# Recurrence with wider merged inverse products, D and Y made in one product, and the scan's step moved inside each level

## What was changed

The W products and their buffer are gone. A_zk @ v is now summed into the same PSUM place as z @ state, inside the scan; where the output is wanted, z and r lie side by side in memory, so that one product with the state gives both D (in one half of the partitions) and r @ state (in the other). D is moved by VectorE for one half of the partitions and by ScalarE for the other. X, its transpose and H lie in one buffer XX of four blocks per head, so that in levels 2 to 4 one product of 64x128 by 128 columns replaces two of 64x64 by 64; two of its four blocks are used. The H products all go to one bank and use two quadrants from level 2 on. The move after levels 2 to 4 is split, ScalarE taking the lower 64 partitions and VectorE the upper 64, and after level 1 VectorE takes one of the parts. The scan's piece is now taken between the two pieces of the solve. The layout of zr in the preparation follows, and one instruction there becomes two.

```diff
...
+    def kind_of(self, name, k, first, n):
+
+        at = self.used[name][0] + first * 4 * CHUNK + (1 - k) * CHUNK
+        return bass.AP(self.tensor, at, [[self.size, P], [4 * CHUNK, n], [(1 + 2 * k) * CHUNK, 2], [1, CHUNK]])
...
     done = object()
     while True:
         ended = next(solve, done) is done
-        ended = next(solve, done) is done and ended
         if scan is not None:
             ended = next(scan, done) is done and ended
+        ended = next(solve, done) is done and ended
         if ended:
...
-        self.XT = [ar.take(f"XTX{i}", 2, 2, 4, CHUNK) for i in range(2)]
+        self.XX = [ar.take(f"XX{i}", 2, 4, 4, CHUNK) for i in range(2)]
...
+    def index(self, s, d, h):
+        return 2 * self.tile(s)[d] + h
+
+    def kinds(self, s, d, a, f, h):
+
+        both = self.zr[d][self.rows(a), f, self.index(s, d, h)].rearrange("p (k t) -> p k t", k=2)
+        return both if h else both[:, ::-1]
+
+    def first_kind(self, s, d, a, f, h):
+        return self.zr[d][self.rows(a), f, self.index(s, d, h), (1 - h) * CHUNK:(2 - h) * CHUNK]
...
     def level_products(self, pe, s, lv, d):
-        XT, N, nc = self.XT[s % 2], self.N, self.nc
+        XX, N, nc = self.XX[s % 2], self.N, self.nc
         if lv == 1:
...
+        for hd in range(4):
             for h in range(2):
-                for g in range(2 if order[1] else 1):
-                    hd = order[g][i]
-                    to = self.rows(h ^ g)
-                    last = nc.tensor.matmul(self.pr.bank[2 * d + g][to, i * CHUNK:(i + 1) * CHUNK], N[self.rows(h), lv % 2, 4 * d + hd],
-                                            XT[self.rows(h), d, 1, self.slot_of(lv, 1, hd)], start=True, stop=True)
+                to = self.rows(h if lv == 1 else 1 - h)
+                last = nc.tensor.matmul(self.pr.bank[2 * d][to, hd * CHUNK:(hd + 1) * CHUNK], N[self.rows(h), lv % 2, 4 * d + hd],
+                                        XX[self.rows(h), d, hd, 3], start=True, stop=True)
...
     def inverse_products(self, pe, s, lv, d):
-        XT, H, nc = self.XT[s % 2], self.H, self.nc
+        XX, nc, bank = self.XX[s % 2], self.nc, self.pr.bank
         pe.wait_ge(self.hm.sem, self.hm.at(self.level(s, lv, d)))
         if lv == 1:
             pe.wait_ge(self.seeded.sem, self.seeded.at(s + 1))
             if d == 0:
                 pe.wait_ge(self.bkmoved.sem, self.bkmoved.at(2 * s + 2))
-        order = self.BANKED[lv]
-        made = order[0] + order[1]
-        if lv < 5:
-            for i in range(len(order[0])):
-                for h in range(2):
-                    for g in range(2 if order[1] else 1):
-                        hd = order[g][i]
-                        r, at = self.rows(h ^ g), 2 * P + i * CHUNK
-                        nc.tensor.matmul(self.pr.bank[2 * d + g][self.rows(h), at:at + CHUNK], XT[r, d, 0, self.slot_of(lv, 0, hd)], H[r, d, made.index(hd)],
-                                         start=True, stop=True)
-        for i in range(2):
+        for hd in range(4):
             for h in range(2):
-                for g in range(2):
-                    hd = self.TURNED[lv][g][i]
-                    r, to, at = self.rows(h ^ self.SWAPPED[lv][hd]), self.rows(h ^ self.SWAPPED[lv + 1][hd]), P + i * CHUNK
-                    last = nc.tensor.matmul(self.pr.bank[2 * d + g][to, at:at + CHUNK], H[r, d, made.index(hd)], XT[r, d, 0, self.slot_of(lv, 0, hd)],
-                                            start=True, stop=True)
+                here, there, col = self.rows(h), self.rows(1 - h), slice(hd * CHUNK, (hd + 1) * CHUNK)
+                if lv == 1:
+                    H, XT = XX[here, d, hd, 1], XX[here, d, hd, 2]
+                    nc.tensor.matmul(bank[2 * d][here, RW_WIDTH + hd * CHUNK:RW_WIDTH + (hd + 1) * CHUNK], XT, H, start=True, stop=True)
+                    last = nc.tensor.matmul(bank[2 * d + 1][there, col], H, XT, start=True, stop=True)
+                elif lv < 5:
+                    both = XX[there, d, hd, h:h + 2].rearrange("p q t -> p (q t)")
+                    last = nc.tensor.matmul(bank[2 * d + h][:, hd * P:(hd + 1) * P], both, both, start=True, stop=True)
+                else:
+                    last = nc.tensor.matmul(bank[2 * d + 1][there, col], XX[there, d, hd, 1], XX[there, d, hd, 2 * h], start=True, stop=True)
...
-        pe.wait_ge(self.xcut.sem, self.xcut.at(s + 1))
-        for d in range(2):
-            for f in range(2):
-                for h in range(2):
-                    for a in range(2):
-                        hd, at = 2 * f + a, RW_WIDTH + self.half(d, h) * P + f * CHUNK
-                        last = nc.tensor.matmul(B[2 + a][rows[h ^ a], at:at + CHUNK], A[rows[h], 4 * d + hd, 2],
-                                                self.vtok[rows[h], self.tile(s)[d], hd * HD:(hd + 1) * HD], start=True, stop=True)
-        last.then_inc(self.wsum.sem, 1)
...
+                nc.vector.tensor_tensor(XX[:, d, :, 1], self.four(B[2 * d][:, 0:RW_WIDTH]), eye, ALU.add).then_inc(self.hm.sem, 1)
             yield
+            if lv < 5:
+                for d in range(2):
+                    dve.wait_ge(self.xs.sem, self.xs.at(self.level(s, lv, d)))
+                    if lv == 1:
+                        dst = XX[:, d, :, 0::2].rearrange("p j q t -> p q j t")
+                        last = nc.vector.tensor_copy(dst, self.four(B[2 * d + 1][:, 0:RW_WIDTH]).unsqueeze(1).to_broadcast([P, 2, 4, CHUNK]))
+                    else:
+                        src = self.pr.psum_pair(self.rows(1), 2 * d * GROUP, (2 * d + 1) * GROUP, 4, P, CHUNK)
+                        last = nc.vector.tensor_copy(XX[self.rows(1), d, :, 0::3].rearrange("p j q t -> p q j t"), src)
+                    last.then_inc(self.xv.sem, 1)
...
-        act.wait_ge(self.wsum.sem, self.wsum.at(s + 1))
-        for a in range(2):
-            nc.scalar.activation(self.W[s % 2][:, :, a], B[2 + a][:, RW_WIDTH:2 * RW_WIDTH].rearrange("p (c n) -> p c n", c=2), ACT.Copy).then_inc(self.wmoved.sem, 1)
...
                 act.wait_ge(self.xs.sem, self.xs.at(self.level(s, lv, d)))
-                parts = XT[:, d].rearrange("p q (g i) t -> p g q (i t)", g=2)
-                if lv in (1, 5):
-                    last = nc.scalar.activation(parts[:, :, 0], self.banks(2 * d, P, 2 * P), ACT.Copy)
                 if lv == 1:
-                    last = nc.scalar.activation(XT[:, d, 1].rearrange("p h t -> p (h t)"), B[2 * d][:, RW_WIDTH:2 * RW_WIDTH], ACT.Copy)
-                if 1 < lv < 5:
-                    last = nc.scalar.activation(parts, self.banks(2 * d, P, 3 * P).rearrange("p g (q n) -> p g q n", q=2), ACT.Copy)
+                    last = nc.scalar.activation(XX[:, d, :, 3], self.four(B[2 * d][:, RW_WIDTH:2 * RW_WIDTH]), ACT.Copy)
+                elif lv < 5:
+                    src = self.pr.psum_pair(self.rows(0), (2 * d + 1) * GROUP + CHUNK, 2 * d * GROUP + CHUNK, 4, P, CHUNK)
+                    last = nc.scalar.activation(XX[self.rows(0), d, :, 2:4].rearrange("p j q t -> p q j t"), src, ACT.Copy)
+                else:
+                    last = nc.scalar.activation(XX[:, d, :, 2], self.four(B[2 * d + 1][:, 0:RW_WIDTH]), ACT.Copy)
                 last.then_inc(self.xm.sem, 1)
...
+        E, U = self.pr.bank[4:6], self.pr.bank[6]
+        tile, out = self.tile(s), self.out(s)
+        col = lambda i: slice(i * HD, (i + 1) * HD)
         pe.wait_ge(self.xm.sem, self.xm.at(10 * (s + 1)))
         for c in range(2):
             n = 2 * s + c
             hf = [self.half(d, c) for d in range(2)]
+            m = n - 2 * self.first_out
+            if out and m:
+                pe.wait_ge(self.ymoved.sem, self.ymoved.at(m))
+            for f in range(2):
+                for g in (1, 0):
+                    for d in range(2):
+                        a = hf[d] ^ g
+                        last = nc.tensor.matmul(E[a][rows(1 - hf[d]), col(2 * d + f)], A[rows(hf[d]), 4 * d + 2 * f + a, 2], self.vtok[rows(hf[d]), tile[d], col(2 * f + a)],
+                                         start=f == 0, stop=out and f == 1)
+            if not out:
+                last.then_inc(self.wsum.sem, 1)
+                pe.wait_ge(self.wsum.sem, self.wsum.at(n + 1))
             pe.wait_ge(self.stepped.sem, self.stepped.at(n + 1))
+            for f in range(2):
+                for d in range(2):
+                    for a in range(2):
+                        state = self.state[rows(a), 2 * d + f]
+                        if out:
+                            last = nc.tensor.matmul(E[a][:, col(2 * d + f)], self.zr[d][rows(a), f, self.index(s, d, hf[d])], state,
+                                                    start=False, stop=f == 1, skip_group_check=True)
+                        else:
+                            last = nc.tensor.matmul(E[a][rows(1 - hf[d]), col(2 * d + f)], self.first_kind(s, d, a, f, hf[d]), state, start=False, stop=f == 1)
+            last.then_inc(self.dsum.sem, 1)
+            yield
```

(89 more changed lines are left out.)

55 lines of the change are left out of this document (23 added, 32 removed).

## What the kernel has to compute

```
A_zb, A_zk, A_rb, A_rk = masked products of z, r (queries) with b, k (keys), 64 x 64 each
X = inverse of (I - A_zb)                      # "solve", by levels 1 to 5
D = z @ state + A_zk @ v                       # "scan"; A_zk @ v is W
U = X @ D
Y = r @ state + A_rk @ v + A_rb @ U            # output, where it is wanted
state = (state + k^T v + b^T U) * decay
```

## Where the time went without the edit

| | |
|---|---|
| median of three runs | 2605.03 us |
| profiled execution | 2611.27 us, its span 2609.4 us |
| TensorE busy | 2508.4 us, 96% of the span |
| VectorE, ScalarE, GpSimd busy | 1081.1, 406.7, 181.1 us |
| mean granted TensorE clock | 0.991 of full speed |
| the recurrence, layer 0 | from 782.20 us (first A products) to 897.91 us (last output moved) |
| the recurrence, layer 1 | its last part ends at 1672.76 us |

### Profiler output for the unedited kernel

How to read it: one execution, slowest core, us unless ns; L and a number is a source line. 1 busy time by engine, 2 the same in 40 slices (tenths; PEclk the granted TensorE clock), 3 DMA queues, 4 the chain that set the end, 5 groups by cost and what they waited for, 6 DMA issues and landing times. The chain is left out here.

```text
span 2609.4 us, 55071 instructions
## 1 busy us (share of the span) xinstructions
PE 2508.4 (96%) x24405; PEld 1601.8 (61%) x24405; DVE 1081.1 (41%) x2172; ACT 406.7 (16%) x929; POOL 181.1 (7%) x193
## 2 busy tenths in 40 slices
PE   8999999999997799999999998899999999999998
PEld 6658988864556578887487556754343443434534
DVE  3684467225775456785833675431001010010102
ACT  1320100112353320000002434220000000000000
POOL 1000000000003101211100003120000000000000
PEclk9999999999999999999999999999999999999999
DMA  9445466522220123443743240389999999999996
GB/s 332 154 163 176 140 221 226 177 81 97 97 58 4 35 65 129 145 145 108 244 161 127 83 122 4 135 334 369 417 412 414 416 409 417 409 412 416 409 417 274
DMA packets 189501, 584.10 MB, mean 224 GB/s; under 512 B 26000, under 2 KB 41100, under 8 KB 172890
## 3 DMA queue, kind: packets, MB, share of 16 engines
q1 hardware_dynamic: 162899, 511.16, 52.0%
q0 software_dynamic: 16016, 59.04, 6.3%
q10 hardware_dynamic: 10359, 10.47, 1.3%
HBM read 570.89 MB, written 9.76 MB: 223 GB/s over the span
## 5 line engine op out<-in xcount | busy, mean ns | idle before, releaser
L3298 PE MATMUL bank<-work 128*32 128x512 f32 (+1 forms) x4608 | 437.7, 539 | 1.9 <-DMA work<-in_moe_w_up 1.6
L1315 PE MATMUL bank<-normed,weight_ring 128*128 128x256 f32 (+2 forms) x1760 | 362.6, 367 | 5.0 <-PEq L2827 2.2
L1315 PEld LDWEIGHTS bank<-normed,weight_ring 128*128 128x128 f32 x1760 | 308.6, 191 | 56.0 <-issue 16.7
L3298 PEld LDWEIGHTS bank<-work 128*32 128x32 f32 x4608 | 150.3, 110 | 283.8 <-issue 277.2
L1315 PE MATMUL bank<-work,weight_ring 128*128 128x256 f32 (+2 forms) x1104 | 281.9, 415 | 4.4 <-PEq L3021 2.2
L750 PE MATMUL bank<-normed,weight_ring 128*128 128x256 f32 (+1 forms) x832 | 266.2, 480 | 0.0
L1315 PEld LDWEIGHTS bank<-work,weight_ring 128*128 128x128 f32 x1104 | 208.1, 191 | 74.7 <-issue 52.2
L256 DVE SCALAR_TENSOR_TENSOR work<-work,small 128x512 f32<-128x512 f32 x336 | 239.6, 755 | 17.8 <-DMA work<-in_mod_w 11.0
L3517 DVE TENSOR_TENSOR work<-bank,work 128x512 f32<-128x512 f32 (+1 forms) x48 | 27.0, 618 | 511.0 <-PE bank L3298 511.0
L750 PEld LDWEIGHTS bank<-normed,weight_ring 128*128 128x128 f32 x832 | 158.8, 192 | 106.1 <-issue 94.1
L3312 PE MATMUL bank<-work 128*32 128x256 f32 x3072 | 167.6, 379 | 0.1
(11 more groups left out here) (391 smaller groups left out, 2398.2 us busy)
## 6 DMA issues: line engine op xcount, KB each, us to landing
work<-in_moe_w_gate SPq DMA_DIRECT2D x64, 1024.0 KB, 20.0
work<-in_moe_w_down SPq DMA_DIRECT2D x64, 1024.0 KB, 15.0
work<-in_mod_w POOLq DMA_DIRECT2D x48, 1024.0 KB, 5.6
work<-in_moe_w_up SPq DMA_DIRECT2D x64, 768.0 KB, 14.9
weight_ring<-in_w_in SPq DMA_DIRECT2D x40, 1024.0 KB, 5.5
weight_ring<-in_moe_w_up SPq DMA_DIRECT2D x32, 1024.0 KB, 22.9
work<-in_moe_w_up SPq DMA_DIRECT2D x32, 1024.0 KB, 22.4
weight_ring<-in_moe_w_down SPq DMA_DIRECT2D x32, 1024.0 KB, 18.4
```

The costliest lines, as they stand in the source:

```text
L1315: last = nc.tensor.matmul(self.banks(gi)[j][:, to], w[:, k, j * P:(j + 1) * P], a, start=k0 + k == 0, stop=k0 + k == final)
L3298: last = nc.tensor.matmul(self.bank[3 * up + a][g * R:(g + 1) * R, 0:n].rearrange("p (b j) -> p b j", j=R), xg[:, a, k], w[:, g], start=k ...
```

## Timing with the edit

Run time went up by 1.1%.

The changed kernel took 2634.11 us (median of four runs, 2627.4 to 2636.08) against 2605.61 us for the kernel before beside it; the ratio is 1.0106 with a 95% interval of 1.0084 to 1.0127. It is slower by about 28 us, where 6 us faster had been forecast.

The account below looks back on a forecast made before the run. The recurrence was taken as bound by a chain of handovers (products, move out of PSUM, next products). About 10 us gained from the removed step less about 4 us back gave 6 us faster: 2599 us, range 2590 to 2608.

Parts of the forecast that it names:

- The merged inverse products: Levels 2 to 4: about 1.2 us more TensorE time each, mostly hidden in waits; 0.3 to 0.6 us lost per tile.
- The step that was removed: Separate W products before level 1, with the wait for ScalarE's move: 1.0 to 1.5 us gained a tile, about 10 us.
- The last scans: Lone scan at each layer's end, with the W products now inside it: 0.5 us lost per layer.
- Beside the preparation: Two of the 8 tiles, solved beside the preparation; counted in the same gain of 1.0 to 1.5 us a tile.
- the stalls in the middle of a group of products: Stalls that end in "issue": fewer instructions should save some of them; no size given.
- The other side that the prediction named: TensorE bounds levels 2 to 4, VectorE's copies queue: 0.7 us a level, 17 us over 24, 2611 us; slower: chance 0.15.
- Its second half: Same case, levels 2 to 4: VectorE's new copies queue behind its scan work; no separate size.

## Review

### Why the prediction was wrong

The change cost about 28 us where a gain of 6 had been forecast. The main cause that a run shows is the merged inverse products: split again alone, they gave 8.4 us back (2625.71 us in place of 2634.11). The rest lies in several smaller costs, and the wait that was removed was worth little. All that was undone together (these products, the product for D and Y, and the shared banks of the very last chunk) brought the kernel to 2620.24 us, about half of the loss; of the other half only parts have a known cause. In the profiles the recurrence grew by 23.4 us: 7.9 in the six steps that run beside a scan, 9.0 in the two last scans and 6.5 beside the preparation.

**The merged inverse products, in the six steps that run beside a scan (7.9 us).** One product of 64x128 weights by 128 columns replaced two of 64x64 by 64, but it computes four blocks of which two are used, and keeps two streams going where four quadrants had four. The prediction held that most of the added TensorE time would hide in waits, with 0.3 to 0.6 us lost per tile. It didn't hide in level 3, which became bound by TensorE: idle for 0.2 us out of 4.9, where before the same level took 2.9 to 3.9 with waits in it. That level holds the scan's second piece as well, grown from 0.64 to 1.70 us. Level 2 grew by 0.5 us, level 4 not at all (3.98 us against 4.02). With these products alone split again and all else as changed, the six steps took 145.7 us in place of 152.3 (before: 144.5), and the kernel 2625.71 us in place of 2634.11. The granted clock was 1.00 over these steps in both, so this is not the clock. The prediction had the size of the product right (0.86 us for 16, measured about 0.9) and what it costs wrong: in the last paired step of layer 1, level 2 to the end took 17.8 us against 15.8 before, 2 us lost.

**The step that was removed (forecast: 1.0 to 1.5 us gained for each of 8 tiles).** Level 1 did become 0.65 us shorter. Two things failed in this term. The wait was priced too high: in the kernel before TensorE stood idle for 0.38 us on ScalarE's move of W, and the products held it for about 0.46 us. And the W products' time was subtracted from the path though they only moved: they now stand in the scan's piece, which with the wider product for D and Y takes 1.67 us in place of 0.64. So level 1 starts 6.00 us after the step's first products, before it was 5.89. Where the piece stands makes no difference to that: ahead of the turning of b and k, as in the changed kernel, or put back behind it, level 1 starts after 6.00 us. With the product for D and Y split it starts after 5.73. Net gain 0.5 us for each of the six paired tiles, not 1.0 to 1.5; the tile beside the preparation of layer 1, at full clock in both, lost 0.2 us up to the end of level 1.

**The last scans (9.0 us; forecast: 0.5 a layer).** Nothing runs beside them, so each added piece shows. A part of the 9.0 is the clock: the changed kernel's profile had a granted clock of 0.62 over layer 1's last scan, 15.53 us, where the run with the inverse products split, which leaves the scan as it was, had 0.83 and 12.95. At 0.83 in both layers that run took 12.94 and 12.95 us, against 9.82 and 9.24 of the kernel before at 0.83 and 0.82: 6.8 us are the change's. The product for D and Y, 64x128 weights by 64 columns, was not in the sum as a cost of its own. It costs by its weights, not by its columns: 16 of them last 1.11 us, and 32 with 64x64 weights last 0.69. Split, it makes a chunk 0.24 us shorter at full clock (5.80 in place of 6.04 us), which is about 1 us of the two scans. Then D and Y share one pair of banks, so the next chunk's W products wait until ScalarE has moved Y; with other banks for the very last chunk a last scan at full clock took 10.2 us, against 11.4, so the wait is 2.4 us of the two scans. The Trainium skill, in "PSUM — Partial Sum Buffer", section "PSUM bank collisions raise a hardware error", is why the wait can't simply be dropped: one engine may not write a bank and quadrant while another reads it. No run here shows such a collision; the price of respecting it is what the two runs show. Of the 6.8 us that leaves about 3.4, which were not isolated; the W products, 0.6 us a chunk, and the U products on two quadrants (0.68 in place of 0.46 us) stand there and were not undone.

**Beside the preparation (6.5 us; forecast: a gain).** The forecast counted these two tiles like the six others. VectorE there holds the preparation's work as well, and the new copies of X stand behind it: two levels of layer 0 took 12.9 us with VectorE's copies and 10.5 with ScalarE's, both at full clock, and 10.2 before. That explains about 2.3 of the 4.4 us of layer 0. Another 1.5 is the clock: level 2 took 7.98 us in the changed kernel's profile, at a granted clock of 0.79, and 6.52 at 1.00 with D and Y split. The kernel before had low clock in its later levels there (0.78 from 800.95 to 810.42 us), so 4.4 is not the difference at equal clock. With the old place of the scan's and the preparation's pieces the two stretches were longer still, 63.6 us against 59.4, and with the inverse products split 60.3 (24.36 against 24.38 in layer 1, at full clock in both); neither is the cause. Layer 1's 2.2 us, which are spread mostly over levels 2 to 5 (1.0, 0.3, 0.2 and 0.4 us) with no single wait behind them, were not isolated.

**What held.** With fewer instructions the stalls in the middle of a group of products went away: over the paired steps of layer 0 the time put down to "issue" fell from 6.3 us to none, and it returned (3.1 us) in a run that split both products. It is part of why those steps lost only 1.3 us each, and of why the two splits together, at 2624.51 us, gained less in them than the two alone. In the kernel before they come 256 TensorE instructions apart, or a multiple of that to within one, as counted in the trace, so they look like a supply of instructions that falls behind where very short products follow each other fast; that is a reading of the counts, and no run changed the number of instructions alone. The other side that the prediction named, TensorE becoming the bound of levels 2 to 4, was the right mechanism for level 3; at 2611 us it was too small, since it left out the last scans and the preparation. Its second half, copies queued behind the scan's work, was not isolated in the six paired steps. With the old order of the pieces they took 148.8 us in place of 152.3, which may hold a part of it, but the whole kernel still took 2634.97 us, as that order loses beside the preparation.

**What stays open.** The kernel with both splits and the free banks still takes 2620.24 us, 15 above before: in the profiles 7.4 of them lie beside the preparation, 3.9 in the paired steps and 1.3 in the last scans, these at a granted clock of 1.00 against 0.83 and 0.82 before, so that more than 1.3 is the change's. The H products on two quadrants and the W products inside the scan were not undone. The difference of 5 us between the medians' and the recurrence's growth was not placed by stage; at equal mean clock (0.995) the two kernels lie about 25 to 26 us apart.

### What to carry to other kernels

Count a merged product by what the array does with it: columns streamed times the number of tiles that can't work beside it, and the columns of its weights when few data columns pass. Half-used output blocks and half-used quadrants are paid in full as soon as the waits around them are shorter than the added time, and a wait that is hidden in one stage (beside a scan) is bare in another (the last scan, the stretch beside other work), so such a change is summed for each stage. When a step is removed by moving its work elsewhere, subtract it only if the new place is off the path. And before a fall of the time is credited to an edit, compare stretches at the same granted clock.

### What the runs showed of the hardware

- 64x128 weights with 64 data columns go out no faster than with 128: about 56 ns each in both groups, while 64x64 weights on two quadrants with 64 columns go out at about 31 ns. The median weight load was 135 ns for 64x64, 188 ns for 64x128, 190 ns for the 128x128 ones of the projections and 141 ns for the 128x128 ones of the turns (L464); why the last differ, no run shows.
- Stalls of 0.3 to 1.3 us named "issue" on TensorE, in the middle of a group of products and mostly 3.6 to 4.2 us apart within a step: 6.3 us in the paired steps of layer 0 with 64x64 products (809 matmul instructions a step), none with the merged ones (680). Counted in the trace of the kernel before, with weight loads and the sequencer's own, the starts of two successive ones (of over 0.2 us) lie 256 instructions of TensorE apart in eight of fifteen cases and 255, 257, 512, 769 or 1023 to 1025 in the others. That points at instructions that come in blocks of 256 and not fast enough; what fetches them, no row shows. The number of instructions in a step doesn't decide it alone: with both products split again one step of 809 had 2.2 us of such stalls and another none.
- The recurrence's stretches with little TensorE work lose the clock differently in each execution. The granted clock over the last scan of layer 1 was 0.62, 0.83 and 1.00 in three of the profiles, and the same code took 15.53 us at 0.62 and 12.95 at 0.83; the fall in the changed kernel stands in this row of its timeline by windows (busy time and instructions of each engine, then the granted clock, DMA share and GB/s):

```profile
1680.00:1690.00 10.00, 7.70 (x128) 7.05 (x130) 1.93 (x5) 1.14 (x3) 0.00 (x0) 0.52 0.01 2
```
